# A two-layer decoder step on eight cores: the latent scaled on ScalarE, its weight row folded into the eviction, two tile turns and one row turn moved up, the key roots in two parts

## The chip, the cores and the metric

The program runs on all eight NeuronCores of one Trainium2 chip (two dies of four cores). Every core runs the same instructions on its own rows. The metric is the device time of the slowest core in microseconds (us); before the change the median of three runs is 912.41 us (911.7 to 914.2).

The engines are called by the profile's names: PE is TensorE (matmuls; PEld its weight loads), DVE is VectorE, ACT is ScalarE, POOL is GpSimd, SP is the engine that issues most DMAs.

## What is computed

One inference step of two layers for 512 prompt positions and eight decode sequences. Layer 0 mixes tokens by multi-head latent attention, layer 1 by a gated short convolution; each layer has a SwiGLU block before and one after its mixer. Only the projection of layer 0's attention and its keys matter here:

```python
def mla_project(h, pos, w_dq, q_a_norm, w_uq, w_dkv, kv_a_norm, q_norm):
    cq = rmsnorm(h @ w_dq, q_a_norm)
    q = jnp.einsum('btr,rhd->bthd', cq, w_uq)
    q = rmsnorm(concat(q[..., :128], rope(q[..., 128:], pos)), q_norm)
    kv = h @ w_dkv
    lat = rmsnorm(kv[..., :256], kv_a_norm)      # the latent
    kr = rope(kv[..., 256:], pos)                # its rotary part
    return q, lat, kr

def mla_keys(lat, kr, w_uk, k_norm):             # for prompt rows and for cached rows
    k_nope = jnp.einsum('...c,chd->...hd', lat, w_uk)
    return rmsnorm(concat(k_nope, broadcast(kr)), k_norm)
```

Scores are then q times k, with softmax and values by `lat` itself (the decode side takes its latents from a paged cache of 2048 positions).

## The kernel before, in words

**Stages.** Each core first runs the first SwiGLU block for all rows (stage A), then stage B, the attention of layer 0, and then stage C: the second block, the whole of layer 1, for its own 64 rows, two rows ahead of them and one decode row (R = 67). Weights come as a stream of 1 MB units through SP (`load_units`, L409); every unit is cut in two pieces, and each piece is split into a high half by ACT (`split_hi`, L457) and a rest by DVE (`split_lo`, L464), so that three matmuls give a product of full precision. A unit is loaded when the unit before it in its slot has been split, and the first units of stage C also wait for points of stage B: the last key product, the decode values.

**Order.** Nothing is scheduled by a planner. Each engine has one queue, written by hand (`stage_B_pe`, `stage_B_act`, `stage_B_dve`, `stage_B_pool`), and semaphores between them. An instruction that waits holds all that stands behind it on its engine.

**Stage B.** There are five row tiles of 128 (NT = 5; tile 4 holds the core's own rows, MAIN = 4) and 16 tiles of the cache, together 21 key tiles. In the order of the PE queue:

- `latents_pe` (L1198) gives h @ w_dkv in four parts (two before and two behind the four products of w_dq); ahead of the last part stand the turn of `cq` (L1240, waits for DVE's `cq`, L1466) and the turn of the core's own rows `x_own` (L1245, 8 transposes).
- DVE evicts each tile's product to `kv_nat` (L1474) times the row's 1/rms of x, `st[S_X]`; ACT has squared it before (L1373). The root of the latent's own norm (R_LAT) follows when all five are there, and then DVE writes `lat` = `kv_nat` x root x weight row `kv_row` (`norm_latent`, L1449, five times).
- POOL rotates the rotary part of the five tiles (L1591 to L1596) and releases `kr_made`.
- `query_pe` (L1064) makes the query in six pieces j = 0 to 5. Piece j waits for `split_lo(UQ + j)`. ACT squares the three finished blocks (L1383), DVE rotates and reduces them (L1591 to L1498) and takes the root R_Q through ACT.
- A key tile i is **turned** in three steps: `turn_pe(i)` (L990) transposes the latent (L1006) and its rotary part (L1007) into one PSUM bank, `turn_act(i)` (L1009) copies it out rounded, `turn_dve(i)` (L1018) takes the rest. There is one bank, so `turn_pe(i)` waits for `turn_dve(i - 1)`.
- `keys_pe(n)` (L1024) makes the key product of tile n, 12 matmuls for the prompt tiles, 18 and a small one from tile 4 on; `ksq_act` squares it, `kss_dve` sums it.
- Ahead of tile 4's keys stand the 16 products of the query with `w_uk` (L1270; its transpose `wukT` is loaded by POOL, L1617), which ACT and DVE split into `qa_hi` and `qa_lo` (L1405, L1517).
- In the loop over tiles 4 to 20 the prompt's scores and softmax are done a step at a time beside the keys (`softmax_pe`, `softmax_act`, `softmax_dve`; step x of `TURNS_S` in iteration n with x = 2(n - 6) or 2(n - 6) + 1).
- At the end stand the values (L1096), the reciprocal and root of the cached tiles' norms (`rec(R_C)`, `root(R_C)`), which DVE applies to the decode scores `scd`, their maximum (L1289, L1291), exp, the decode values (L1297) and the output products (L1309, L1325).

ACT's functions come from tables, and only one set is in place: sqrt from the start of stage B, exp from the first exp of the softmax, sqrt again by a one-column `warm` at L1423, exp again at L1425.

Of the kernel before, what the change touches and what calls it, by code (L numbers as in the profile page):

```python
# [181 lines left out]
class Chain:  # L182
# [5 lines left out]
    def link(self, ins):  # L188
        self.n += 1
        ins.then_inc(self.sem, 1)  # L190
        self.eng.wait_ge(self.sem, self.n)


def build(nc, a, out):
    ctx = ExitStack()
    AREA = 12384
    with ctx:
# [730 lines left out]
        R_X, R_CQ, R_LAT, R_Q, R_K, R_C = range(6)  # L928
# [289 lines left out]
        def stage_B_pe(pe):  # L1218
# [18 lines left out]
            latents_pe(pe, 2)  # L1237
            pe.wait_ge(cq_ready, 1)
# [4 lines left out]
            pe.wait_ge(xstat_read, 1)  # L1243
            for k in range(KD):
                mm = nc.tensor.transpose(ps[0:R, X_BANK[k // 4], k % 4 * P:(k % 4 + 1) * P], x_own[:, k, :], ident[:])  # L1245
            mm.then_inc(xrow_turned, 1)
            latents_pe(pe, 3)

            for j in range(6):
                query_pe(pe, j)  # L1250
            turn_pe(pe, 0)
# [13 lines left out]

            pe.wait_ge(wukT_in, 16)
# [5 lines left out]
            turn_pe(pe, MAIN)  # L1272
# [73 lines left out]
        def stage_B_act(act):  # L1346
# [33 lines left out]
            nc.scalar.copy(ident_r[:], ident[:])  # L1380
            for i, j in enumerate(UQ_BLOCK):
                act.wait_ge(piece_used, UQ + 2 * i + 2)
                nc.scalar.activation(q_sq[0:R, j * 512:(j + 1) * 512], ps[0:R, U_BANK[j], :], ACT.Square).then_inc(q_sq_made, 1)  # L1383
            turn_act(act, 0)
            turn_act(act, 1)
            ksq_act(act, 0)
            turn_act(act, 2)
            root(act, R_Q, qss[0:R, 2, :], qss[0:R, 3, :], ATTN_SCALE ** 2)
# [12 lines left out]
            nc.scalar.copy(qrd[:], qT_r[:, :, NQ])  # L1401
            act.wait_ge(qa_prod, 1)
# [6 lines left out]
            turn_act(act, MAIN)  # L1409
            ksq_act(act, MAIN - 1)  # L1410
            for n in range(MAIN, NKT):
# [8 lines left out]
                if n == NT:  # L1420
                    root(act, R_K, rk[:, 0:NT, :], rkt[:, 0:NT, :])
                softmax_act(act, 2 * (n - SOFT_FROM) + 1)
            nc.scalar.activation(warm[:, 1:2], ones[:, 0:1], ACT.Sqrt)  # L1423
            root(act, R_C, rk[:, NT:, :], rkt[:, NT:, :])
# [15 lines left out]
        def stage_B_dve(dve, step):  # L1440
# [7 lines left out]
            def norm_latent(t):  # L1448
                nc.vector.scalar_tensor_tensor(out=lat[:, t, :], in0=kv_nat[:, t, 0:CL], scalar=st[:, S_LR, t:t + 1],  # L1449
                                               in1=kv_row[:], op0=ALU.mult, op1=ALU.mult).then_inc(lat_made, 1)  # L1450

# [31 lines left out]
            for t in range(2, NT):  # L1483
                norm_latent(t)
# [677 lines left out]
```

## Time and profile before

| | us |
|---|---|
| median of three runs | 912.41 |
| the profiled execution, its own time | 914.31 |
| its span on the slowest core (core 1) | 912.7 |
| PE busy in the span | 860.2 (94%) |
| DVE busy | 696.0 (76%) |
| ACT busy | 515.6 (56%) |
| POOL busy | 237.7 (26%) |

The span runs from the first to the last instruction; 1.6 us of the profiled execution lie around it. The chain that ended last is PE for 74%, and 7% each for DVE and for "issue" (an engine that waits for nothing the profile shows). Stage B lies between 384 and 562 us of the span. A busy share near 100% in one stage says that the engine sets the pace there; a bracket behind a row of the timeline says how long the engine sat idle before it, and which instruction ended the wait.

### The profile page before, as it was taken

To read this page: it belongs to the slowest core of one execution; us is meant where nothing else is said; L and a number is where in the kernel's file an instruction comes from. 1 tells how busy PE (TensorE), PEld (TensorE's weight loads), DVE (VectorE), ACT (ScalarE), POOL (GpSimd) and SP (SyncE) were. 2 spreads that over 40 slices of the span, in tenths; PEclk is the share of its full clock that TensorE was granted. 3 is DMA by queue.
4 is the path that set the end of the run, shared out by engine and by line. 5 is a ranking of instruction groups with operands and counts; after the bars stand their busy time and mean duration, and the time that the engine had idled before them with its cause. 6 is when DMAs were issued, how large, how long until landed. Compare 5 with 4: busy or idle time off the path is not lost.

```text
span 912.7 us, 17308 instructions; the slowest of 8 cores (905.6 to 912.7 us)
## 1 busy us (share of the span) xinstructions
PE 860.2 (94%) x5450; PEld 700.1 (77%) x5450; DVE 696.0 (76%) x787; ACT 515.6 (56%) x722; POOL 237.7 (26%) x214
## 2 busy tenths in 40 slices
PE   5979999999999999997999989999999998979998
PEld 4879899999999999985888856556655675545656
DVE  4788968969967765977565735898879987859986
ACT  5643453543553454573542415978687777748784
POOL 4953614605622440943000002000200002740000
PEclk9999999999999999999999989999999999989999
DMA  8314223222324214376112059999999999999970
GB/s 251 109 47 139 70 88 122 88 99 94 122 88 139 94 59 134 122 248 241 47 48 93 1 176 327 290 338 344 344 335 339 343 344 335 341 345 345 323 297 13
DMA packets 27889, 176.10 MB, mean 193 GB/s; under 512 B 4080, under 2 KB 4746, under 8 KB 8732
## 3 DMA queue, kind: packets, MB, share of 16 engines
q1 hardware_dynamic: 27084, 170.18, 55.4%
q0 software_dynamic: 720, 4.82, 1.5%
q8 instruction: 49, 0.80, 0.3%
q14 instruction: 36, 0.29, 0.1%
HBM read 174.63 MB, written 0.37 MB: 192 GB/s over the span
## 4 chain that ended last, share of the span: by engine, by line
PE 74%; issue 7%; DVE 7%; POOL 5%; ACT 4%; DMA 1%; DVEq 0%; SPq 0%; ACTq 0%; POOLq 0%
PE ps L1711 13%; PE ps L1325 11%; PE ps L505 10%; PE ps L1714 7%; PE ps L514 6%; PE ps L515 6%; PE ps L516 6%; PE ps L1044 5%; PE ps L1336 1%; ACT w_hi L457 1%; DVE w_lo L464 1%; DMA xT<-in_xT 1%; DVE down_t L893 1%; POOL uT L1961 1%; PE ps L980 1%
## 5 line engine op out<-in xcount | busy, mean ns | idle before, releaser
L464 DVE TENSOR_TENSOR w_lo<-raw,w_hi 128x1024 fp32r<-128x1024 f32 (+2 forms) x214 | 256.2, 1216 | 64.5 <-ACT w_hi L457 63.1
L457 ACT CAST w_hi<-raw 128x1024 fp32r<-128x1024 f32 (+2 forms) x220 | 202.4, 935 | 105.2 <-PE ps L505 41.9
L464 DVE TENSOR_TENSOR w_lo<-raw_c,w_hi 128x1024 fp32r<-128x1024 f32 x112 | 131.6, 1228 | 8.1 <-ACT w_hi L457 6.3
L1711 PE MATMUL ps<-w_hi,hc_hi 128*67 128x512 f32 (+1 forms) x336 | 125.8, 379 | 7.3 <-ACT hc_hi L1678 3.8
L1711 PE MATMUL ps<-w_lo,hc_hi 128*67 128x512 f32 (+1 forms) x336 | 125.1, 377 | 0.0
L457 ACT CAST w_hi<-raw_c 128x1024 fp32r<-128x1024 f32 x114 | 114.2, 1049 | 10.4 <-PE ps L1325 8.0
L1714 PE MATMUL ps<-w_hi,hc_lo 128*67 128x512 f32 (+1 forms) x336 | 97.6, 377 | 2.0 <-DVE hc_lo L1693 2.0
L514 PE MATMUL ps<-h_hi,w_hi 128*128 128x258 f32 x304 | 86.5, 284 | 0.2 <-DVE gate_t L823 0.2
L515 PE MATMUL ps<-h_lo,w_hi 128*128 128x258 f32 x304 | 86.5, 284 | 0.0
L516 PE MATMUL ps<-h_hi,w_lo 128*128 128x258 f32 x304 | 86.4, 284 | 0.0
L514 PE MATMUL ps<-mix_hi,w_hi 128*128 128x258 f32 x228 | 65.4, 287 | 9.6 <-ACT ps L733 9.4
L1711 PEld LDWEIGHTS ps<-w_hi,hc_hi 128*67 128x67 f32 x336 | 46.2, 137 | 36.2 <-issue 12.3
L655 POOL TENSOR_TENSOR raw<-raw 128x512 f32<-128x512 f32 x19 | 29.1, 1530 | 150.7 <-DMA raw<-in_stream 83.1
L1714 PEld LDWEIGHTS ps<-w_hi,hc_lo 128*67 128x67 f32 x336 | 45.4, 137 | 29.8 <-issue 3.3
L505 PE MATMUL ps<-g_hi,w_hi 128*128 128x258 f32 x332 | 66.8, 282 | 0.0
L505 PE MATMUL ps<-g_lo,w_hi 128*128 128x258 f32 x332 | 66.8, 282 | 0.0
L505 PE MATMUL ps<-g_hi,w_lo 128*128 128x258 f32 x332 | 66.8, 282 | 0.0
L1711 PEld LDWEIGHTS ps<-w_lo,hc_hi 128*67 128x67 f32 x336 | 46.2, 138 | 24.2
L515 PE MATMUL ps<-mix_lo,w_hi 128*128 128x258 f32 x228 | 64.7, 284 | 0.0
L516 PE MATMUL ps<-mix_hi,w_lo 128*128 128x258 f32 x228 | 64.5, 283 | 0.0
L514 PEld LDWEIGHTS ps<-h_hi,w_hi 128*128 128x128 f32 x304 | 58.0, 191 | 0.4 <-issue 0.4
L516 PEld LDWEIGHTS ps<-h_hi,w_lo 128*128 128x128 f32 x304 | 58.0, 191 | 0.0
(368 smaller groups left out, 1869.7 us busy)
## 6 DMA issues: line engine op xcount, KB each, us to landing
raw<-in_stream SPq DMA_DIRECT2D x69, 1024.0 KB, 11.3
raw_c<-in_stream SPq DMA_DIRECT2D x57, 1024.0 KB, 15.6
raw_k<-in_stream SPq DMA_DIRECT2D x10, 1024.0 KB, 14.8
raw_s<-in_stream SPq DMA_DIRECT2D x10, 1024.0 KB, 14.5
raw<-in_stream SPq DMA_DIRECT2D x14, 512.0 KB, 4.4
raw<-in_stream SPq DMA_DIRECT2D x10, 640.0 KB, 3.9
xT<-in_xT SPq DMA_DIRECT2D x4, 516.0 KB, 9.3
wukT<-in_w_ukT POOLq DMA_DIRECT2D x1, 1024.0 KB, 10.2
```

The source lines that it names most:

```text
L457: nc.scalar.copy(kept(q)[0], raw_piece(q)).then_inc(hi_made, 1)
L464: nc.vector.tensor_tensor(lo, raw_piece(q), hi, ALU.subtract).then_inc(lo_made, 1)
L505: mm = nc.tensor.matmul(ps[:, b0 + b, 0:HALF], x, y[:, b * HALF:(b + 1) * HALF], start=s, stop=e)
L514: nc.tensor.matmul(o, wh, mh(k), start=fresh and k == 0, stop=False, skip_group_check=not fresh)
L515: nc.tensor.matmul(o, wh, ml(k), start=False, stop=False, skip_group_check=not fresh)
L516: mm = nc.tensor.matmul(o, wl, mh(k), start=False, stop=k == KH - 1, skip_group_check=not fresh)
L655: nc.gpsimd.tensor_tensor(half_of(0, 1), g1, u1, ALU.add)
L893: nc.vector.scalar_tensor_tensor(out=two(down_t[:]), in0=slot(q), scalar=0.5, in1=two(inv[:]), op0=ALU.mult, op1=ALU.mult).then_inc(job_re ...
L1044: mm = nc.tensor.matmul(ps[:, b + i, 0:w], x[:, c, :], m[:, c, i * w:(i + 1) * w], start=s, stop=last)
L1325: mm = nc.tensor.matmul(ps[0:R, b, :], x, w[:, q % NW, i * 512:(i + 1) * 512], start=first, stop=False)
L1711: nc.tensor.matmul(o, hc_hi[:, k, :], m, start=start, stop=False)
L1714: mm = nc.tensor.matmul(o, hc_lo[:, k, :], piece(q, k % kk, w)[0], start=False, stop=k == KD - 1)
```

## The change

The parts of the change:

1. The latent's weight row goes into DVE's eviction to `kv_nat` (one instruction of 256 columns with the row and one of 64 without it, in place of one of 320), and the scaling by the root goes from DVE to ACT (`norm_latent` becomes an ACT copy with a scale, five times), between the query's squares and tile 0's and 1's turns. The copy of `ident_r` and the root R_Q move on ACT, the root ahead of the first key square.
2. On PE the turn of `x_own` goes ahead of the turn of `cq`, and tile 0's turn ahead of the last query piece.
3. Tile 4's turn goes ahead of the products with `w_uk` on PE, ahead of `qa_hi` on ACT and ahead of `qa_lo` on DVE.
4. Exp's table is fetched by a `warm` column ahead of the first softmax exp, sqrt's by one behind the square of tile 19.
5. The roots of the cached keys are taken in two parts: tiles 5 to 19 (120 columns) before tile 20's sum, and tile 20 alone (8 columns) behind it.

```diff
@@ stage_B_pe
             latents_pe(pe, 2)
+            pe.wait_ge(xstat_read, 1)
+            for k in range(KD):
+                mm = nc.tensor.transpose(ps[0:R, X_BANK[k // 4], k % 4 * P:(k % 4 + 1) * P], x_own[:, k, :], ident[:])
+            mm.then_inc(xrow_turned, 1)
             pe.wait_ge(cq_ready, 1)
...
             mm.then_inc(cq_turned, 1)
 
-            pe.wait_ge(xstat_read, 1)
-            for k in range(KD):
-                mm = nc.tensor.transpose(ps[0:R, X_BANK[k // 4], k % 4 * P:(k % 4 + 1) * P], x_own[:, k, :], ident[:])
-            mm.then_inc(xrow_turned, 1)
             latents_pe(pe, 3)
 
             for j in range(6):
+                if j == 5:
+                    turn_pe(pe, 0)
                 query_pe(pe, j)
-            turn_pe(pe, 0)
...
             keys_pe(pe, 2)
 
+            turn_pe(pe, MAIN)
             pe.wait_ge(wukT_in, 16)
...
             mm.then_inc(qa_prod, 1)
-            turn_pe(pe, MAIN)
             keys_pe(pe, MAIN - 1)
@@ stage_B_act
             split_hi(act, UQ + 5)
-            nc.scalar.copy(ident_r[:], ident[:])
-            for i, j in enumerate(UQ_BLOCK):
+            act.wait_ge(root_made, R_LAT + 1)
+
+            def norm_latent(t):
+                act.wait_ge(kv_made, t + 1)
+                nc.scalar.activation(lat[:, t, :], kv_nat[:, t, 0:CL], ACT.Copy, scale=st[:, S_LR, t:t + 1]).then_inc(lat_made, 1)
+
+            def square_query(i):
+                j = UQ_BLOCK[i]
                 act.wait_ge(piece_used, UQ + 2 * i + 2)
...
+            norm_latent(0)
+            square_query(0)
+            norm_latent(1)
+            square_query(1)
             turn_act(act, 0)
+            for t in range(2, NT):
+                norm_latent(t)
+            square_query(2)
             turn_act(act, 1)
+            nc.scalar.copy(ident_r[:], ident[:])
+            root(act, R_Q, qss[0:R, 2, :], qss[0:R, 3, :], ATTN_SCALE ** 2)
             ksq_act(act, 0)
             turn_act(act, 2)
-            root(act, R_Q, qss[0:R, 2, :], qss[0:R, 3, :], ATTN_SCALE ** 2)
...
             nc.scalar.copy(qrd[:], qT_r[:, :, NQ])
+            turn_act(act, MAIN)
             act.wait_ge(qa_prod, 1)
...
-            turn_act(act, MAIN)
             ksq_act(act, MAIN - 1)
...
+                if 2 * (n - SOFT_FROM) + 1 == TURNS_S.index(("max", 0)):
+                    nc.scalar.activation(warm[:, 3:4], ones[:, 0:1], ACT.Exp)
+                if n == NKT - 2:
+                    nc.scalar.activation(warm[:, 1:2], ones[:, 0:1], ACT.Sqrt)
                 softmax_act(act, 2 * (n - SOFT_FROM) + 1)
-            nc.scalar.activation(warm[:, 1:2], ones[:, 0:1], ACT.Sqrt)
-            root(act, R_C, rk[:, NT:, :], rkt[:, NT:, :])
+            root(act, R_C, rk[:, NT:NKT - 1, :], rkt[:, NT:NKT - 1, :])
+            root(act, R_L, rk[:, NKT - 1:, :], rkt[:, NKT - 1:, :])
@@ stage_B_dve
-            def norm_latent(t):
-                nc.vector.scalar_tensor_tensor(out=lat[:, t, :], in0=kv_nat[:, t, 0:CL], scalar=st[:, S_LR, t:t + 1],
-                                               in1=kv_row[:], op0=ALU.mult, op1=ALU.mult).then_inc(lat_made, 1)
...
-                nc.vector.tensor_scalar(kv_nat[:, t, :], ps[:, 1 + t, 0:KVW], st[:, S_X, t:t + 1], None, ALU.mult).then_inc(kv_made, 1)
+                nc.vector.scalar_tensor_tensor(out=kv_nat[:, t, 0:CL], in0=ps[:, 1 + t, 0:CL], scalar=st[:, S_X, t:t + 1],
+                                               in1=kv_row[:], op0=ALU.mult, op1=ALU.mult)
+                nc.vector.tensor_scalar(kv_nat[:, t, CL:KVW], ps[:, 1 + t, CL:KVW], st[:, S_X, t:t + 1], None, ALU.mult
+                                        ).then_inc(kv_made, 1)
             split_lo(dve, UQ + 3)
             rec(R_LAT, st[:, S_T, :], st[:, S_LAT, :], 1.0 / CL)
-            dve.wait_ge(kv_made, NT)
             split_lo(dve, UQ + 4)
-            dve.wait_ge(root_made, R_LAT + 1)
-            norm_latent(0)
-            norm_latent(1)
             split_lo(dve, UQ + 5)
-            for t in range(2, NT):
-                norm_latent(t)
...
             kss_dve(dve, 1)
+            turn_dve(dve, MAIN)
             dve.wait_ge(qa_hi_made, 1)
...
-            turn_dve(dve, MAIN)
             kss_dve(dve, MAIN - 2)
...
+            def rec_keys(index, first, end):
+                dve.wait_ge(kss_made, end)
+                tiles = rkt[:, first:end, :]
+                link(nc.vector.tensor_tensor(tiles, kss[:, first:end, :],
+                                             krss[:, first:end].unsqueeze(2).to_broadcast([P, end - first, H]), ALU.add))
+                rec(index, tiles, tiles, 1.0 / HD)
+
+            rec_keys(R_C, NT, NKT - 1)
             keep_scores(NKT - 1)
             kss_dve(dve, NKT - 1)
-            dve.wait_ge(kss_made, NKT)
...
+            rec_keys(R_L, NKT - 1, NKT)
 
-            dve.wait_ge(root_made, R_C + 1)
+            dve.wait_ge(root_made, R_L + 1)
```

Where the instructions stand. On ACT, from the split of the last query piece on (`w_hi`; `lat` is the scaled latent, `q_sq` the query's squares, `krT` and `latT_hi` a tile's turn), before:

```order
L457 CAST w_hi<-raw 128x1024
L1380 CAST ident_r<-ident 128x128
L1383 ACTIVATE q_sq<-ps 67x512 x3
L1015 COPY krT<-ps 64x128
L1016 CAST latT_hi<-ps 128x256
L1015 COPY krT<-ps 64x128
L1016 CAST latT_hi<-ps 128x256
L1056 ACTIVATE ksq<-ps 128x1024
```

and with the change:

```order
L457 CAST w_hi<-raw 128x1024
L1385 ACTIVATE lat<-kv_nat,st 128x256
L1390 ACTIVATE q_sq<-ps 67x512
L1385 ACTIVATE lat<-kv_nat,st 128x256
L1390 ACTIVATE q_sq<-ps 67x512
L1015 COPY krT<-ps 64x128
L1016 CAST latT_hi<-ps 128x256
L1385 ACTIVATE lat<-kv_nat,st 128x256 x3
L1390 ACTIVATE q_sq<-ps 67x512
L1015 COPY krT<-ps 64x128
L1016 CAST latT_hi<-ps 128x256
L1401 CAST ident_r<-ident 128x128
```

Two scalings stand ahead of tile 0's turn and three between it and tile 1's; the third query square now stands behind tile 0's turn.

On DVE, from the root's reciprocal of the latent to the first rotation of the query (`w_lo` are splits), before:

```order
L1446 RECIPROCAL st<-st 128x5
L464 TENSOR_TENSOR w_lo<-raw,w_hi 128x1024
L1449 SCALAR_TENSOR_TENSOR lat<-kv_nat,st,kv_row 128x256 x2
L464 TENSOR_TENSOR w_lo<-raw,w_hi 128x1024
L1449 SCALAR_TENSOR_TENSOR lat<-kv_nat,st,kv_row 128x256 x3
L1591 TENSOR_TENSOR rope_t<-ps,cosr 67x256
```

and with the change:

```order
L1466 RECIPROCAL st<-st 128x5
L464 TENSOR_TENSOR w_lo<-raw,w_hi 128x1024 x2
L1610 TENSOR_TENSOR rope_t<-ps,cosr 67x256
```

The five instructions on `lat` are gone from this queue, and nothing stands in their place.

On PE, around the last query piece (the matmuls of w_hi and w_lo with cqT), before:

```order
L980 MATMUL ps<-w_hi,cqT_hi 67x512
L981 MATMUL ps<-w_lo,cqT_hi 67x512
L982 MATMUL ps<-w_hi,cqT_lo 67x512
L1006 MATMUL ps<-ident,lat 128x128 x2
L1007 MATMUL ps<-ident,kr 64x128
L1006 MATMUL ps<-ident,lat 128x128 x2
L1007 MATMUL ps<-ident,kr 64x128
```

and with the change:

```order
L1006 MATMUL ps<-ident,lat 128x128 x2
L1007 MATMUL ps<-ident,kr 64x128
L980 MATMUL ps<-w_hi,cqT_hi 67x512
L981 MATMUL ps<-w_lo,cqT_hi 67x512
L982 MATMUL ps<-w_hi,cqT_lo 67x512
L980 MATMUL ps<-w_hi,cqT_hi 67x512
L981 MATMUL ps<-w_lo,cqT_hi 67x512
L982 MATMUL ps<-w_hi,cqT_lo 67x512
L1006 MATMUL ps<-ident,lat 128x128 x2
L1007 MATMUL ps<-ident,kr 64x128
```

The last query piece (six matmuls) now stands between the turns of tiles 0 and 1.

## Rows read from the trace of the kernel before

**Rows 1.** The head of the profile's page: span and the eight cores.

```profile
span 912.7 us, 17308 instructions; the slowest of 8 cores (905.6 to 912.7 us)
```

**Rows 2.** Busy time by stretch: PE, PEld, DVE, ACT, POOL; granted clock; DMA share; GB/s.

```profile
422.50:426.00 3.50, 3.02 (x9) 2.54 (x10) 2.19 (x7) 0.53 (x2) 0.00 (x0) 0.52 1.02 351
531.60:535.20 3.60, 3.60 (x9) 2.35 (x8) 1.37 (x4) 0.32 (x1) 0.00 (x0) 0.53 0.93 314
545.20:552.20 7.00, 7.00 (x32) 6.21 (x32) 0.87 (x2) 0.76 (x2) 0.00 (x0) 0.51 0.95 324
584.00:604.00 20.00, 20.00 (x91) 11.98 (x90) 18.63 (x19) 16.14 (x18) 0.00 (x0) 1.00 1.00 331
```

**Rows 3.** Timeline of PE, 404 to 443 us: start, duration, instruction, idle before.

```profile
404.28 0.44 PE L1240 MATMUL ps<-ident,cq 67*128 67x67 f32 x4 [0.81 <-DVE cq L1466]
404.55 1.04 PE L1245 MATMUL ps<-ident,x_own 128*67 128x128 f32 x8
...
418.00 0.42 PE L980 MATMUL ps<-w_hi,cqT_hi 128*67 128x512 f32 x1 [1.10 <-DVE w_lo L464]
...
422.98 0.66 PE L1006 MATMUL ps<-ident,lat 128*128 128x128 f32 x2 [3.08 <-DVE latT_lo L1021]
...
427.47 0.38 PE L1006 MATMUL ps<-ident,lat 128*128 128x128 f32 x2
...
431.41 0.68 PE L1258 MATMUL ps<-ident,q_sb 67*128 67x67 f32 x8 [0.65 <-DVE q_sb L1507]
...
435.51 3.68 PE L1270 MATMUL ps<-qT_n,wukT 128*128 128x67 f32 x32
...
442.93 0.41 PE L1006 MATMUL ps<-ident,c_lat 128*128 128x128 f32 x2 [0.62 <-DVE latT_lo L1021]
```

**Rows 4.** Timeline of DVE, 414 to 436 us.

```profile
414.95 1.43 DVE L1449 SCALAR_TENSOR_TENSOR lat<-kv_nat,st,kv_row 128x256 f32<-128x256 f32 x2
...
417.77 1.73 DVE L1449 SCALAR_TENSOR_TENSOR lat<-kv_nat,st,kv_row 128x256 f32<-128x256 f32 x3
419.43 0.41 DVE L1591 TENSOR_TENSOR rope_t<-ps,cosr 67x256 f32<-67x256 f32 x1
...
424.45 0.20 DVE L1446 RECIPROCAL qss<-qss 67x8 f32<-67x8 f32 x1
...
435.67 0.43 DVE L1021 TENSOR_TENSOR latT_lo<-ps,latT_hi 128x256 fp32r<-128x256 f32 x1 [2.55 <-ACT latT_hi L1016]
```

**Rows 5.** Timeline of ACT, 406 to 420 us.

```profile
406.99 0.48 ACT L1373 ACTIVATE lat<-ps,st 128x256 f32<-128x256 f32 x1
...
414.00 1.05 ACT L457 CAST w_hi<-raw 128x1024 fp32r<-128x1024 f32 x1
...
419.67 0.59 ACT L1383 ACTIVATE q_sq<-ps 67x512 f32<-67x512 f32 x1 [3.44 <-PE ps L982]
```

**Rows 6.** Timeline of POOL: the rotation's last step, the issue of w_uk's transpose; its landing.

```profile
416.05 0.72 POOL L1596 TENSOR_TENSOR kr<-kr_t 128x160 f32<-128x160 f32 x1
...
418.38 0.61 POOL L1617 DMA_DIRECT2D wukT<-in_w_ukT  x1
...
wukT<-in_w_ukT POOLq DMA_DIRECT2D x1, 1024.0 KB, 10.2
```

**Rows 7.** Timelines of ACT and of PE at the first softmax exp.

```profile
504.00 1.28 ACT L1153 ACT_TABLE_LOAD   x1 [0.90 <-DVE sc L1185]
505.30 1.09 ACT L1153 ACTIVATE sc<-sc 128x1056 f32<-128x1056 f32 x1
...
507.58 0.41 PE L1006 MATMUL ps<-ident,c_lat 128*128 128x128 f32 x2 [1.07 <-DVE ct_lo L1021]
```

**Rows 8.** Timelines of DVE and of PE behind the last key tile.

```profile
527.22 0.95 DVE L1446 RECIPROCAL rkt<-rkt 128x128 f32<-128x128 f32 x1
...
530.14 0.27 PE L1289 MATMUL ps<-ident,dd 128*8 128x128 f32 x1 [0.83 <-DVE dd L1556]
...
531.27 0.35 PE L1291 MATMUL ps<-dd,ones 8*128 8x8 f32 x2 [0.86 <-DVE dd L1559]
```

More of the change, by code:

```diff
@@ L927, in build @@
         S_X, S_XR, S_LAT, S_LR, S_CQ, S_CR, S_T = range(7)
-        R_X, R_CQ, R_LAT, R_Q, R_K, R_C = range(6)
+        R_X, R_CQ, R_LAT, R_Q, R_K, R_C, R_L = range(7)
         X_BANK = (7, 0)
@@ L1545, in stage_B_dve @@
                     nc.vector.tensor_reduce(krss[:, NT:], rope_sq.rearrange("p (t c) -> p t c", t=PAGES), AX.X, ALU.add)
+            def rec_keys(index, first, end):
[5 more added lines that the diff above has]
+            rec_keys(R_C, NT, NKT - 1)
             keep_scores(NKT - 1)
             kss_dve(dve, NKT - 1)
-            dve.wait_ge(kss_made, NKT)
-            link(nc.vector.tensor_tensor(rkt[:, NT:, :], kss[:, NT:, :], krss[:, NT:].unsqueeze(2).to_broadcast([P, PAGES, H]), ALU.add))
-            rec(R_C, rkt[:, NT:, :], rkt[:, NT:, :], 1.0 / HD)
-            dve.wait_ge(root_made, R_C + 1)
+            rec_keys(R_L, NKT - 1, NKT)
+            dve.wait_ge(root_made, R_L + 1)
             dve.wait_ge(scd_kept, NKT - MAIN)
```

## The prediction

> **What bounds the kernel now.** I read the page's head, then the busy time by stretch, then the timelines of PE, DVE and ACT over stage B, where every edit lies. The span is 912.7 us on core 1, and the other cores end up to 7.1 us earlier [rows 1]. In stage C PE is busy 20.00 of 20 us [rows 2], and nothing is edited there: what stage B gives back early should come out at the end almost whole. In stage B PE waits, and each wait is short and has one releaser: 0.81 us for the query latent `cq`, 1.10 us for the split of the last query piece, 3.08 us for tile 0's rest, 0.65 us for the scaled query, 0.62 us for tile 4's rest [rows 3], 1.07 us at the first exp [rows 7], 0.83 and 0.86 us behind the last key tile [rows 8]. Two stretches of PE's work behind such waits run at a granted clock of 0.52 and 0.53, near the lower of the two levels (1.2 GHz of 2.4) [rows 2]; the first follows the idle of 3.08 us, the second the two waits of 0.83 and 0.86.
>
> So the question is which of these waits go, what takes their place, and whether the clock stays up.
>
> **The turn of x_own moved up.** PE waits 0.81 us for `cq`, and then turns `cq` and `x_own`, the latter 1.04 us long [rows 3]. The turn of `x_own` needs nothing new, so it fills the idle. The last latents begin about 0.8 us earlier, and what hangs on them: the five squares and evictions, ACT's splits of the last query pieces, the latent's root. The eviction in two parts I cost at nothing: 256 and 64 columns for 320; even at 0.1 us more for each of five tiles it is 0.5 us on DVE, and the splits behind it wait for ACT's.
>
> **The scaling off DVE.** Five scalings hold DVE 1.43 us and, from 417.77 to 419.43, 1.66 us [rows 4]: together 3.1 us that stand ahead of the query's rotation, and the rotation stands ahead of tile 0's rest, which ends PE's wait at 422.98 [rows 3]. Without them, and with 0.8 us from above, tile 1's turn starts at 422.98 - 3.9 = 419.1 us instead. Ends of the range: the rotation now begins while POOL still rotates. POOL's last step before the release ended at 416.77 [rows 6]; the two scalings beside POOL took 0.72 us each, the three behind it 0.58 [rows 4], a quarter less, so what DVE does in the 3.5 us from 419.43 to 422.98 can stretch by up to 0.9. Nothing below zero: nothing is added on DVE there. I take 0.1 us, since four of the rotation's operands come from PSUM, unlike the scaling's; 419.2.
>
> Is it then ACT that is late? The splits end near 414.00 + 1.05 - 0.8 = 414.25 [rows 5]. A scaling of 128x256 with a pointer on ACT is nearest to the square of that size, 0.48 us [rows 5]; the upper end is the cast of 1024 columns from SBUF, 1.05 us [rows 5]. Ahead of tile 1's copies stand five scalings, three squares of 0.59 us [rows 5] and tile 0's copies (half a us), 2.3 us and five times the scaling. At 0.48 us ACT is through with them at 419.0, before tile 1's turn is done on PE (419.2 and its 0.6). It sat idle 3.44 us there before [rows 5], so it has the room. At 1.05 us each it is through at 421.8, 2.0 us too late. The Trainium skill, page ScalarE: Activation LUTs, section Rules for kernel authors, says to do a multiplication on VectorE and not on ScalarE; by that rule this part of the change would be a loss, and it is the last rival below. Here the square's 0.48 us on ACT [rows 5] stands against 0.58 to 0.72 us for the scaling on DVE [rows 4], so the trace does not bear the rule out at this place.
>
> **Tile 0's turn ahead of the last query piece.** The piece waited 1.10 us for a split [rows 3] that stood behind two scalings on DVE; now it is behind none. In front of it is a new wait, for POOL's rotated part: 416.77 - 0.8 = 416.0 us [rows 6]. PE was through the first five pieces at 418.00 - 1.10 = 416.9 [rows 3] and now is at 416.1 to 416.4, so this wait is short. Piece and turn took 422.98 - 3.08 - 418.00 = 1.9 us [rows 3]; they end near 418.2, before the 419.2 at which tile 1's turn can start. PE's idle falls from 3.08 to about 1.0 us.
>
> An idle of 1.10 us was there before, at 418.00, and the clock did not fall in it; the stretch at 0.52 begins with the work behind the 3.08 us [rows 2, 3]. So I expect the full clock. Tile 1's turn with tile 0's keys then takes what the next pair takes: 431.41 - 0.65 - 427.47 = 3.29 us instead of 427.47 - 422.98 = 4.49 [rows 3]: 1.2 us.
>
> **The query's root ahead of the first key square.** PE waited 0.65 us for the scaled query [rows 3]. The reciprocal stood ready at 424.65 [rows 4], but the root was queued on ACT behind a key square that waits for PE. Now it is ahead of it, and the query is ready during tile 1's keys: 0.65 us.
>
> **Tile 4's turn ahead of the w_uk products.** PE's wait of 0.62 us [rows 3] goes. But the turn needs tile 3's rest, which ends at 435.67 + 0.43 = 436.10 [rows 4], while PE was free at 435.51 [rows 3]: a new wait of 0.6 us ahead of the products, with all of PE's queue behind it. Zero, give or take 0.2. The products also need w_uk's transpose. POOL issued its load at 418.38, 10.2 us before it landed [rows 6]; 0.8 us earlier it lands at 427.8, and the products come near 435.51 - 5.1 = 430.4 us. A margin of 2.6 us is left.
>
> First sum: 3.8 + 1.2 + 0.65 + 0, some 5.6 us at tile 4's keys.
>
> **The loop.** The table load of 1.28 us began only when the scores came, after 0.90 us of idle; exp followed 0.02 us behind the load, and PE then waited 1.07 us [rows 7]. Loaded at 503.1, with some 0.2 for the one column, exp starts at 504.5 to 504.6 instead of 505.30: 0.8 us, at most the 1.07. The Trainium skill, ScalarE: Activation LUTs, section What ACT_TABLE_LOAD costs, gives 2.66 us for a switch with its drain; by that exp would start at 506.0 and this step would cost 0.7 us. Here the row shows 1.28 and 0.02, so the figure is not met.
>
> **The tail.** The reciprocal of 128 columns took 0.95 us [rows 8], one of 8 columns 0.20 [rows 4]; with the sum and the root some 1.0 us less on DVE's chain. The other 120 columns are done while tile 20's keys are squared (DVE idles there). PE can use only the 0.83 us that it waited at 530.14 [rows 8]: 0.8. Sqrt's table is loaded while ACT waits for keys. The wait of 0.86 stays.
>
> With one wait of 0.86 us instead of two I expect that the second stretch, 3.60 us at 0.53, runs at full clock: 3.60 x (1 - 0.53) = 1.7 us. The third, 7.00 us at 0.51 [rows 2], stays.
>
> **Sum:** 5.6 + 0.8 + 0.8 + 1.7 = 8.9 us. The profiled execution took 914.31 us, its span 912.7 with 1.6 around it, and stands 1.9 above the median of 912.41. Taken off its own time that is 905.4, off the median **903.5 us**.
>
> **The rivals.**
>
> - The clock falls all the same, behind the remaining 1.0 us or the remaining 0.86. For it: the second stretch followed waits of under 1 us each [rows 2, 8], and the slowest of eight cores counts. Against: the 1.10 us at 418.00. It takes back 1.2, 1.7 or 2.9 us: 904.7 to 906.4.
> - DVE is slower beside POOL, or ACT's scalings cost up to 1.05 us: 0.9 to 2.0 us back, 904.4 to 905.5.
> - The weight stream sets the end: DMA is busy 1.00 of the time in stage C [rows 2]. Against: PE is busy all of it as well. Its first loads there wait for the last key product, which moves by 5.6 + 0.8 us: 912.4 - 6.4 = 906.0.
> - The clock does better: the third stretch goes too, with the waits ahead of it now at other moments: 7.00 x 0.49 = 3.4 us more, 900.1.
> - No change: the gain of the first sum is eaten by ACT's queue, as below, at about 2 us a scaling: 912.4 + 2.6 - 3.3 = 911.7.
> - Slower: ACT's queue becomes the bound. At X us a scaling, tile 1's copies can begin at 414.25 + 2.3 + 5X; before they could behind the turn of 422.98 and its 0.66 [rows 3], near 423.9. From X = 1.5 on the first sum is a loss, and against the other 3.3 us of gain it is slower by over 2.7 us (0.3%, below) from X = 2.7: at 3 us, 912.4 + 7.6 - 3.3 = 916.7. The rows speak against it: 0.48 and 1.05 us [rows 5]. The Trainium skill's rule on multiplications named above (ScalarE: Activation LUTs, Rules for kernel authors) points this way.
>
> That the change does not do what it says is excluded by the order shown above.
>
> **The numbers.** A measurement of this kernel tells about 0.3% from no change, 2.7 us. Chances: the forecast 0.52; the clock falls 0.20; DVE or ACT a little late 0.09; the stream 0.05; the third stretch 0.06; no change 0.04; slower 0.04. Faster by over 0.3%: 0.92; within: 0.04; slower: 0.04. The range goes from the third stretch's 900.1, 900.0, to 908.0, the clock's 906.4 with some of the late engines' cost on top; it leaves out the last two cases and the corners, some 0.15.
>
> **What would show it.** Right: the turn of `x_own` directly behind the latents with no 0.81 us; PE's idle before tile 1's turn near 1.0 us with the clock at 1.00 behind it; no wait before the query's turn; a new wait of about 0.6 us before tile 4's turn; exp's load ahead of the wait; no idle before the decode maximum's transpose and the clock up behind it. Wrong: scalings of over 0.8 us on ACT, tile 1's turn later than 420.5 us on a core that reaches the latents as core 1 did, a clock near 0.5 behind either wait, or an end of stage B that is 8 us earlier with an end of the kernel that is not.

## The result, and the profile after

The changed kernel takes 0.9884 of the time before, 95% interval 0.9867 to 0.9901: 901.5 us at the 912.06 us that the kernel before took beside it (four runs). The forecast was 903.5 us. Two of its four runs took 903.13 and 901.42 us; the other two (916.94 and 944.53 us), two of ten later ones (917.47 us, left out of their ratio, and 914.22 us, counted in it) and some experiments lost time on a die or a chip with a lower granted clock, so that only stage lengths ahead of stage C (a to d, below) are compared for such runs. The ten later runs gave 0.9919 (0.9893 to 0.9945), the last experiment below; without the 914.22 us, the mean of the eight that remain is 903.8 us, 0.9905.

The head of the page after, the busy times of its engines and its chain of waits by engine; the profiled execution took 903.13 us:

```profile
span 901.6 us, 17326 instructions; the slowest of 8 cores (896.9 to 901.6 us)
...
PE 858.8 (95%) x5450; PEld 700.2 (78%) x5450; DVE 693.7 (77%) x790; ACT 517.7 (57%) x729; POOL 238.0 (26%) x214
...
PE 81%; POOL 5%; DVE 4%; issue 4%; ACT 3%; DMA 1%; SPq 0%; DVEq 0%; ACTq 0%; POOLq 0%
```

The slowest core is now core 4. Its `cq` starts on DVE at 401.95 us, that of [rows 3] on core 1 at 403.39: 1.44 us have to be added to a time of after before it is laid beside one of before.

The busy time by stretch, after, at the three places of [rows 2] that ran near half clock, and in stage C (columns as there; the clock is the last but two):

```profile
418.10:424.50 6.40, 6.40 (x32) 5.19 (x33) 5.05 (x12) 2.89 (x9) 1.13 (x2) 1.00 1.01 366
523.00:526.60 3.60, 3.56 (x16) 2.28 (x17) 2.15 (x6) 0.32 (x1) 0.00 (x0) 1.00 0.94 344
535.00:542.00 7.00, 7.00 (x36) 6.02 (x36) 0.87 (x2) 0.76 (x2) 0.00 (x0) 0.59 0.96 308
576.00:596.00 20.00, 20.00 (x92) 12.00 (x90) 18.65 (x18) 16.10 (x18) 0.00 (x0) 1.00 1.00 337
```

The first and the second stretch, 0.52 and 0.53 in [rows 2], run at 1.00; the third is still there; stage C is as full as it was.

The timeline of PE after, which answers to [rows 3]:

```profile
401.87 1.03 PE L1240 MATMUL ps<-ident,x_own 128*67 128x128 f32 x8
402.84 0.44 PE L1244 MATMUL ps<-ident,cq 67*128 67x67 f32 x4
...
408.27 0.42 PE L980 MATMUL ps<-w_hi,cqT_hi 128*67 128x512 f32 x1 [0.54 <-DVE kv_nat L1492]
...
415.79 0.41 PE L1006 MATMUL ps<-ident,lat 128*128 128x128 f32 x2 [0.44 <-POOL kr L1615]
...
418.10 0.41 PE L1006 MATMUL ps<-ident,lat 128*128 128x128 f32 x2 [0.42 <-DVE latT_lo L1021]
...
421.31 0.38 PE L1006 MATMUL ps<-ident,lat 128*128 128x128 f32 x2
...
424.41 0.66 PE L1259 MATMUL ps<-ident,q_sb 67*128 67x67 f32 x8
...
429.44 0.41 PE L1006 MATMUL ps<-ident,lat 128*128 128x128 f32 x2 [0.78 <-DVE latT_lo L1021]
...
429.79 3.69 PE L1272 MATMUL ps<-qT_n,wukT 128*128 128x67 f32 x32
```

The waits of 0.81, 1.10, 3.08, 0.65 and 0.62 us are gone. In their place stand 0.54, 0.44, 0.42 and 0.78 us: two at the first query piece and at tile 0's turn that were not there before, one ahead of tile 1's turn, one ahead of tile 4's. Tile 1's turn starts at 418.10 (419.54 in the time of before; the forecast was 419.2), and tile 2's follows 3.21 us later instead of 4.49.

What ends these waits, in the timelines of DVE, of ACT and of POOL after, which answer to [rows 4], [rows 5] and [rows 6]:

```profile
406.30 0.47 DVE L1490 SCALAR_TENSOR_TENSOR kv_nat<-ps,st,kv_row 128x256 f32<-128x256 f32 x1
406.69 0.27 DVE L1492 TENSOR_SCALAR kv_nat<-ps,st 128x64 f32<-128x64 f32 x1
406.88 0.47 DVE L1490 SCALAR_TENSOR_TENSOR kv_nat<-ps,st,kv_row 128x256 f32<-128x256 f32 x1
...
415.53 0.42 DVE L1614 TENSOR_TENSOR q_sb<-rope_t 67x256 f32<-67x256 f32 x1
415.88 0.94 DVE L1615 TENSOR_TENSOR q_sb<-rope_t 67x256 f32<-67x256 f32 x1
...
417.33 0.41 DVE L1021 TENSOR_TENSOR latT_lo<-ps,latT_hi 128x256 fp32r<-128x256 f32 x1
```

```profile
412.56 0.51 ACT L1385 ACTIVATE lat<-kv_nat,st 128x256 f32<-128x256 f32 x1
...
413.44 0.50 ACT L1385 ACTIVATE lat<-kv_nat,st 128x256 f32<-128x256 f32 x1
...
416.83 1.31 ACT L1385 ACTIVATE lat<-kv_nat,st 128x256 f32<-128x256 f32 x3
```

```profile
409.45 1.61 POOL L1610 TENSOR_TENSOR kr_t<-kv_nat,cosr 128x160 f32<-128x160 f32 x1 [10.68 <-DVE kv_nat L1492]
...
415.13 0.52 POOL L1615 TENSOR_TENSOR kr<-kr_t 128x160 f32<-128x160 f32 x1
415.79 0.74 POOL L1633 TENSOR_TENSOR kr_t<-kr 128x320 f32<-128x320 f32 x1
```

The first step of POOL's rotation in the kernel before:

```profile
411.46 0.52 POOL L1591 TENSOR_TENSOR kr_t<-kv_nat,cosr 128x160 f32<-128x160 f32 x1 [11.25 <-DVE kv_nat L1474]
```

A scaling on ACT takes 0.50 us. The chain to tile 1's turn still runs through DVE, now without the scalings: the rotation's last step took 0.94 us, its twin ahead of it 0.42, and it lies beside POOL's 0.74 us of 415.79. It does so on all eight cores. POOL's own rotation was not quicker but slower: 6.20 us (409.45 to 415.65) for 5.31 before (411.46 to 416.77).

At the first exp and behind the last key tile, the timelines of ACT, DVE and PE after, which answer to [rows 7] and [rows 8]:

```profile
496.46 1.28 ACT L1439 ACT_TABLE_LOAD   x1
497.76 0.20 ACT L1439 ACTIVATE warm<-ones 128x1 f32<-128x1 f32 x1
497.87 1.07 ACT L1153 ACTIVATE sc<-sc 128x1056 f32<-128x1056 f32 x1
```

```profile
516.39 0.90 DVE L1466 RECIPROCAL rkt<-rkt 128x120 f32<-128x120 f32 x1
...
519.61 0.20 DVE L1466 RECIPROCAL rkt<-rkt 128x8 f32<-128x8 f32 x1
```

```profile
500.13 0.41 PE L1006 MATMUL ps<-ident,c_lat 128*128 128x128 f32 x2 [0.31 <-DVE ct_lo L1021]
...
521.91 0.27 PE L1290 MATMUL ps<-ident,dd 128*8 128x128 f32 x1
523.04 0.36 PE L1292 MATMUL ps<-dd,ones 8*128 8x8 f32 x2 [0.86 <-DVE dd L1578]
...
533.83 0.26 PE L1303 MATMUL ps<-ident,mx 8*128 8x8 f32 x2 [0.99 <-DVE mx L1594]
534.52 1.75 PE L1310 MATMUL ps<-oL,wuv 128*128 128x67 f32 x14 [0.44 <-DVE oL L1596]
```

The wait of 1.07 us at the exp is 0.31 now, the one of 0.83 us ahead of the decode maximum is gone, the one of 0.86 stays, and the two of 0.99 and 0.44 us ahead of the third stretch are as they were.

**By stage, on all eight cores.** One core can mislead, so the lengths between five marks of the traces follow, for the experiments too: from `cq` on DVE to the query's turn (a), to the products with `w_uk` (b), to the decode maximum's transpose (c), to the decode output's transpose (d), and from the output products to the start of the second block's last row products (e). In us:

| | a | b | c | d | e |
|---|---|---|---|---|---|
| before | 28.0-28.4 (26.9 on core 6) | 4.1 | 94.6-94.7 | 13.5-13.6 (11.9 on cores 0, 7) | 111.4 (108.2 core 0, 113.0 core 7) |
| after | 22.4-22.6 | 5.4 | 92.1-92.2 | 11.9 | 111.4 (108.2 cores 1, 7; 113.0 core 3) |

By the medians of the eight cores: 5.9 less in a, 1.3 more in b (tile 4's turn and its wait, which stood in c before), 2.5 less in c, 1.6 less in d: 8.8 us before rounding. The forecast's sum was 8.9.

### The profile page after: what moved, and what is told of

Read it like the earlier page. It is cut to its first block, busy times and chain, and to the rows that moved or that the text cites. A ratio compares the mean times of both kernels' runs of the same rounds, so it can differ in the third digit from the quotient of the medians.

```text
span 901.6 us, 17326 instructions; the slowest of 8 cores (896.9 to 901.6 us)
## 1 busy us (share of the span) xinstructions
PE 858.8 (95%) x5450; PEld 700.2 (78%) x5450; DVE 693.7 (77%) x790; ACT 517.7 (57%) x729; POOL 238.0 (26%) x214
## 4 chain that ended last, share of the span: by engine, by line
PE 81%; POOL 5%; DVE 4%; issue 4%; ACT 3%; DMA 1%; SPq 0%; DVEq 0%; ACTq 0%; POOLq 0%
PE ps L1730 14%; PE ps L505 13%; PE ps L1326 11%; PE ps L1733 7%; PE ps L514 7%; PE ps L515 7%; PE ps L516 7%; PE ps L1044 5%; PE ps L1337 1%; ACT w_hi L457 1%; DMA xT<-in_xT 1%; PE ps L980 1%; PE ps L982 1%; PE ps L981 1%; POOL uT L1980 1%
## 5 line engine op out<-in xcount | busy, mean ns | idle before, releaser
L1730 PEld LDWEIGHTS ps<-w_hi,hc_hi 128*67 128x67 f32 x336 | 46.5, 138 | 34.6 <-issue 10.6
```

What stands on the lines that cost most here:

```text
L1730: nc.tensor.matmul(o, hc_hi[:, k, :], m, start=start, stop=False)
```

## The experiments

**The clock, 1: the roots in two parts alone, in the kernel before.**

```diff
+                if n == NKT - 2:
+                    nc.scalar.activation(warm[:, 1:2], ones[:, 0:1], ACT.Sqrt)
                 softmax_act(act, 2 * (n - SOFT_FROM) + 1)
-            nc.scalar.activation(warm[:, 1:2], ones[:, 0:1], ACT.Sqrt)
-            root(act, R_C, rk[:, NT:, :], rkt[:, NT:, :])
+            root(act, R_C, rk[:, NT:NKT - 1, :], rkt[:, NT:NKT - 1, :])
+            root(act, R_L, rk[:, NKT - 1:, :], rkt[:, NKT - 1:, :])
...
+            rec_keys(R_C, NT, NKT - 1)
             keep_scores(NKT - 1)
             kss_dve(dve, NKT - 1)
...
+            rec_keys(R_L, NKT - 1, NKT)
```

The early load of sqrt's table comes with it.

> The kernel before, with only the key roots taken in two parts and sqrt's table fetched behind tile 19's square. Lengths are compared per core, between marks on TensorE and VectorE. Theory (the clock follows the waits): the decode maximum's transpose comes 0.8 us earlier after the query-with-w_uk products, and the stretch from it to the decode output's transpose is 11.9 us on all eight cores, where before six of eight had 13.5: 0.8 + 1.7 = 2.5 us in all on those cores, median near 910. Rival (the lower clock there has another cause than the two waits, the weight stream or the shape of the matmuls): 0.8 us alone, and six of eight cores keep 13.5 us.

Ratio 0.9976 (0.9965 to 0.9987). Length c 93.8 to 93.9, 0.8 less; length d 11.9 on all eight cores, where it had been 13.5 on six. The stretch behind the one wait that is left, by the windows of this kernel:

```profile
529.30:532.90 3.60, 3.60 (x17) 2.28 (x18) 2.15 (x6) 0.32 (x1) 0.00 (x0) 1.00 1.01 412
```

With 0.83 us of idle ahead of the 0.86, the clock fell on six cores of eight; without, on none. Both terms of the tail, forecast at 0.8 and 1.7 us, come from this part alone: 0.8 and 1.6 by the medians.

**The clock, 2: the idle ahead of tile 1's turn filled, in the kernel before.** The matmuls' result is read by nobody.

```diff
             turn_pe(pe, 0)
+            for n in range(3):
+                nc.tensor.matmul(ps[:, CQT_BANK, :], ones[0:R, :], x_row[0:R, 0:512], start=True, stop=True)
             for n in range(2):
```

> The kernel before, with three matmuls whose result nobody reads put into TensorE's 3.08 us of idle ahead of tile 1's turn; no wait is removed. Theory (the idle lets the clock fall): granted clock 1.00 behind it on all cores, and the query latent to the query's turn takes 26.9 us, as before only on core 6, where the other seven took 28.0 to 28.5; every other length as before. Rival (the keys were slow for another reason, such as the loads that land then): 28.4 us as before.

Length a 26.7 to 26.9 on all eight cores. The fillers on PE, the idle that remains, and the window behind it:

```profile
417.84 2.74 PE L1253 MATMUL ps<-x_row,ones 67*128 67x512 f32 x6
...
421.08 0.41 PE L1006 MATMUL ps<-ident,lat 128*128 128x128 f32 x2 [0.51 <-DVE latT_lo L1021]
```

```profile
421.10:424.30 3.20, 3.20 (x16) 2.56 (x17) 1.66 (x6) 0.53 (x2) 0.00 (x0) 1.00 0.96 372
```

The turn stands 18.7 us behind that of `cq`, as in [rows 3]. So the first slow stretch came from PE's idle, and cost 1.5 us by the medians, beside the idle itself.

**The clock, 3: the third stretch, in the changed kernel.** Two unread matmuls ahead of the waits of 0.99 and 0.44 us.

```diff
+            nc.tensor.matmul(ps[:, D_BANK, :], ones[0:R, :], x_row[0:R, 0:512], start=True, stop=True)
             pe.wait_ge(od_made, 1)
...
+            nc.tensor.matmul(ps[:, D_BANK, 0:256], ones[0:R, :], x_row[0:R, 0:256], start=True, stop=True)
             pe.wait_ge(wuv_in, 16)
```

> The changed kernel, with one matmul of 512 columns and one of 256 whose results nobody reads put into TensorE's two idles (0.99 and 0.44 us) around the decode output's transpose. Theory (idle lets the clock fall): the output products and what follows run at full clock on all eight cores, 108.3 us to the end of the output projection's mark on every core where six of eight had 111.3 to 113.1; the slowest core gains some 3 us, near 898.5 against 901.5. Rival (the narrow products of 8 and 67 columns let it fall, not the idle): 111.4 us on most cores as before, and no gain or a loss of some tenths.

Length e is 108.2 on all eight cores, against 111.4 to 113.0 on six of eight; ratio to the kernel before 0.9874 (0.9857 to 0.9890), median 900.73 us. The time expected was 898.5 us, 3 us off the 901.5 of the first measurement; against the 0.9905 of the later runs, 0.9874 is 2.8 us less. The timeline of PE on core 5, and its window:

```profile
533.32 0.28 PE L1304 MATMUL ps<-ident,mx 8*128 8x8 f32 x2
533.53 0.70 PE L1307 MATMUL ps<-x_row,ones 67*128 67x256 f32 x2
534.07 3.73 PE L1312 MATMUL ps<-oL,wuv 128*128 128x67 f32 x32
```

```profile
534.00:541.00 7.00, 7.00 (x49) 5.66 (x48) 1.44 (x3) 2.15 (x4) 0.00 (x0) 1.00 0.84 267
```

The transposes still come when DVE lets them; only the clock behind them differs.

**The scaling on DVE again,** all else of the change kept (the eviction in one piece).

```diff
-            for t in range(2, NT):
-                norm_latent(t)
             square_query(2)
...
+            dve.wait_ge(root_made, R_LAT + 1)
+            norm_latent(0)
+            norm_latent(1)
             split_lo(dve, UQ + 5)
+            for t in range(2, NT):
+                norm_latent(t)
```

> The changed kernel, with the eviction whole and the five scalings back on VectorE, behind the splits as in the kernel before; every other part of the change stays. Theory (the scalings on VectorE were the wait): the query latent to the query's turn takes 3.1 us more than the changed kernel's 22.4, and 1.2 to 1.5 more where the clock falls behind the longer idle: 25.5 to 27.0. Rival (the gain came from the order on TensorE and of ScalarE's root, not from VectorE's queue): 22.4 to 23.

Length a 26.4 to 27.6, 3.9 to 5.1 more (by the medians 4.2), on two cores above the expected 27.0; one run took 908.45 us. Tile 1's turn and tile 2's on PE, core 1:

```profile
420.48 0.66 PE L1006 MATMUL ps<-ident,lat 128*128 128x128 f32 x2 [3.40 <-DVE latT_lo L1021]
...
425.11 0.38 PE L1006 MATMUL ps<-ident,lat 128*128 128x128 f32 x2
```

The wait is 3.0 us longer than the changed kernel's 0.42. The one of 0.44 us at tile 0's turn is gone in exchange, and the turn of tile 1 comes 2.6 us later behind `cq`: 18.8 us against 16.1. The pair behind it takes 4.63 us instead of 3.21, at a granted clock of 0.65 (5.71 us on core 4). This is the change's largest part: 2.6 us of delay, and 1.4 or more of clock.

**The turn of x_own back behind cq's.**

```diff
             latents_pe(pe, 2)
-            pe.wait_ge(xstat_read, 1)
-            for k in range(KD):
-                mm = nc.tensor.transpose(ps[0:R, X_BANK[k // 4], k % 4 * P:(k % 4 + 1) * P], x_own[:, k, :], ident[:])
-            mm.then_inc(xrow_turned, 1)
             pe.wait_ge(cq_ready, 1)
```

The four lines stand behind the turn of `cq` instead.

> The changed kernel, with the turn of the core's own rows back behind the turn of the query latent. Theory: TensorE waits 0.8 us for the query latent again and everything up to tile 1's turn is 0.8 us later: 23.2 us from the query latent to the query's turn instead of 22.4. Rival (the dearer eviction and POOL's rotation set the start of the queries, not the last latents): 22.4 to 22.7.

Length a 23.2 to 23.4: 0.8 us more, as by the theory.

**Tile 0's turn back behind the last query piece.**

```diff
             for j in range(6):
-                if j == 5:
-                    turn_pe(pe, 0)
                 query_pe(pe, j)
+            turn_pe(pe, 0)
```

> The changed kernel, with tile 0's turn back behind the last query piece. Theory (the turn must be done before VectorE is through with the rotation): tile 0's rest comes when TensorE has done the last piece and ScalarE its copies; the piece starts at 415.3 instead of 416.1 and the turn 1.4 us behind it, so tile 0's rest is ready 0.4 to 0.8 us later than now: 22.8 to 23.2 us from the query latent to the query's turn instead of 22.4. Rival (VectorE is late anyway): 22.4, no difference.

Length a 22.9 to 23.1: 0.5 to 0.6 us more. Tile 1's turn on PE, core 4, and the window behind it:

```profile
420.25 0.41 PE L1006 MATMUL ps<-ident,lat 128*128 128x128 f32 x2 [1.50 <-ACT lat L1384]
```

```profile
420.25:423.45 3.20, 3.20 (x15) 2.53 (x16) 2.13 (x7) 1.63 (x6) 1.13 (x2) 1.00 0.99 361
```

PE's waits join to one of 1.50 us, and the clock holds behind it. The bracket names the scaling that ended last, but this turn needs only the second one, done long before; what it waited for is tile 0's rest on DVE, which ended at 419.89, 0.36 us ahead of the turn, as in the changed kernel (417.74 and 418.10).

**The price of the eviction in two parts.**

```diff
-                nc.vector.scalar_tensor_tensor(out=kv_nat[:, t, 0:CL], in0=ps[:, 1 + t, 0:CL], scalar=st[:, S_X, t:t + 1],
-                                               in1=kv_row[:], op0=ALU.mult, op1=ALU.mult)
-                nc.vector.tensor_scalar(kv_nat[:, t, CL:KVW], ps[:, 1 + t, CL:KVW], st[:, S_X, t:t + 1], None, ALU.mult
-                                        ).then_inc(kv_made, 1)
+                nc.vector.tensor_scalar(kv_nat[:, t, :], ps[:, 1 + t, 0:KVW], st[:, S_X, t:t + 1], None, ALU.mult).then_inc(kv_made, 1)
```

> The changed kernel, with the eviction as one instruction of 320 columns; the latent's weight row is left out of the computation. It prices what the eviction in two parts costs. Theory (0.11 us per tile on VectorE that only moves TensorE's and POOL's waits): the first query piece starts 0.4 to 0.5 us earlier and POOL's rotation with it, and tile 1's turn within 0.2 us of the changed kernel's, because VectorE's splits wait for ScalarE: 22.2 to 22.4 us from the query latent to the query's turn. Rival (the eviction is on the path): 21.9 or less.

Length a 22.3 to 22.6, between 0.2 less and 0.1 more. The first query piece starts 0.1 us earlier at most, not the expected 0.4 to 0.5. On PE, core 7, two waits of this part:

```profile
412.75 0.42 PE L980 MATMUL ps<-w_hi,cqT_hi 128*67 128x512 f32 x1 [0.38 <-DVE kv_nat L1490]
...
422.58 0.41 PE L1006 MATMUL ps<-ident,lat 128*128 128x128 f32 x2 [0.77 <-ACT lat L1385]
```

What PE no longer waits at the first query piece (0.38 for 0.54) and at tile 0's turn it waits again at tile 1's; there too it is tile 0's rest on DVE, ended at 422.18, that it waits for. The run changes one thing more. POOL's steps now lie elsewhere beside DVE's, and the two steps of the rotation share the delay differently:

```profile
420.32 0.59 DVE L1611 TENSOR_TENSOR q_sb<-rope_t 67x256 f32<-67x256 f32 x1
420.84 0.41 DVE L1612 TENSOR_TENSOR q_sb<-rope_t 67x256 f32<-67x256 f32 x1
```

So this price is that of the eviction and of the new moments together.

**Tile 4's turn back behind the products with w_uk** (on PE; ACT's and DVE's parts of it likewise).

```diff
-            turn_pe(pe, MAIN)
             pe.wait_ge(wukT_in, 16)
...
             mm.then_inc(qa_prod, 1)
+            turn_pe(pe, MAIN)
             keys_pe(pe, MAIN - 1)
```

> The changed kernel, with tile 4's turn back behind the products with w_uk, on all three engines. Theory (one wait was traded for another): the products start 1.2 us earlier after the query's turn (4.1 us instead of 5.4), and TensorE waits some 0.6 us ahead of the turn of tile 5; the sum up to the decode maximum is 97.5 us within 0.3, as in the changed kernel (5.4 + 92.1). Rival (this move gained as well): 0.6 to 1 us more, 98.1 to 98.5.

Lengths b and c 4.1 and 93.1, together 97.1 to 97.2; with the change 97.5 to 97.6. The move costs 0.4 us by the medians. The wait that it brings is 0.78 us, and the one that it takes away, ahead of the first cached tile's turn, 0.61 here. That is 0.2 us of it. A part of the rest lies behind the first cached tile's turn: tile 4's keys start 0.44 us behind it in this run (core 0) and 0.59 us in the changed kernel (core 4), where DVE ends the last split that they need (`wuk_lo`, L1534) only at 436.59.

```profile
432.81 0.41 PE L1006 MATMUL ps<-ident,c_lat 128*128 128x128 f32 x2 [0.61 <-DVE latT_lo L1021]
...
433.25 0.71 PE L1044 MATMUL ps<-wuk_hi,latT_hi 128*128 128x344 f32 x3
```

```profile
436.15 0.38 PE L1006 MATMUL ps<-ident,c_lat 128*128 128x128 f32 x2
...
436.74 0.72 PE L1044 MATMUL ps<-wuk_hi,latT_hi 128*128 128x344 f32 x3
```

**Exp's early table load left out.**

```diff
-                if 2 * (n - SOFT_FROM) + 1 == TURNS_S.index(("max", 0)):
-                    nc.scalar.activation(warm[:, 3:4], ones[:, 0:1], ACT.Exp)
```

> The change without the column that fetches exp's table early. Theory (the load of 1.28 us was on the path with 0.8 us of it): 0.8 us more between the w_uk products and the decode maximum, 92.9 us instead of 92.1. Rival 1 (the switch costs 2.66 us, and the wait that was left hides the rest): 0.3 us or less. Rival 2 (the wait of over 1 us ahead of tile 13's turn lowers the clock behind it): 2 us or more.

Length c 92.9 to 93.0 on all eight cores, 0.8 more: the theory.

**The change again, and a version that goes further:** the two fillers of the third experiment on the clock, and tile 4's turn back.

> The changed kernel again, beside the version below. Stage theory (the gain is the 9.0 us that the rows of stage B show): 0.990 of the time before, 0.988 to 0.992. Rival (a part of the measured gain of 1.16% came from stage A and C, and is there again): 0.987 to 0.988.

> The change, with unread matmuls ahead of the two waits around the turn of the decode output, and with tile 4's turn back behind the products with w_uk. Clock theory: the output products and what follows run at full clock on all eight cores, 108.2 us from them to the out-projection's last rows instead of 111.4; the move of the turn gives 0.3 more; together 3 to 3.5 us less than the changed kernel of this call. Rival (the slowest core is held by the weight stream or by another core): under 1 us less.

The changed kernel: 0.9919 (0.9893 to 0.9945), median 904.39 us of ten runs; lengths a to d as in its first profile, while e is 108.2 on four cores, where it was so on two. The 8.8 us of the stages leave 0.9904 of 912.4: the 0.9905 of the eight runs named with the result, inside this interval, and just outside the first, which rests on two runs; its 10.6 us did not come back. The further version: 0.9868 (0.9854 to 0.9883), median 900.21 us, 4.2 below the median of all ten and 3.5 below that of those eight (903.7); length e 108.2 on all cores, b and c together 97.1 to 97.2. It has the lowest median of these kernels. That tile 4's turn adds to the fillers (900.73 alone) is too small to be told from the times; only the stages show it.

## Why the prediction was right, and where it was off

The time came out 2.0 us below the forecast in the first measurement (901.5) and 1.5 above it in the second (0.9919 of 912.41 is 905.0; 903.7 by 0.9905), in its range each time. By its steps:

- **x_own, 0.8 us:** right, 0.8 by the experiment that turns it back, in which PE also waits at other places.
- **The scaling off DVE:** the direction and the size were right. ACT's 0.50 us sits at the lower end of the bounds, by the square's row, and ACT idled 1.74 us ahead of tile 0's copies. The Trainium skill's rule of doing a multiplication on VectorE (ScalarE: Activation LUTs, Rules for kernel authors), which it gives with a price per element in bf16, does not hold at this place, where the data is fp32: with the scaling on DVE length a is 3.9 to 5.1 us longer. The scarce thing was DVE's queue, not the price of one instruction.
- **Contention, taken as 0.1 us with 0.9 as the end:** mis-sized. One step, `q_sb` L1615, took 0.94 us beside POOL against 0.41 for the same step before, 0.5 us; it ended at 416.82, 0.29 us behind POOL's. It has two operands in SBUF; the four with an operand in PSUM took 0.41 us each beside POOL. In the run with the whole eviction POOL's instruction meets the step ahead instead: that one takes 0.59 us and ends 0.28 us behind POOL's (420.91 and 420.63), and the last step is back at 0.41. The forecast weighed the contention only on DVE's side. POOL's steps stretched as well (the first took 1.61 us for 0.52, beside a split of DVE's that ran to 410.66), and its rotation ended at 417.09 in the time of before, 1.1 us behind the forecast's 416.0: hence the wait of 0.44 us at tile 0's turn, which was to be short. The Trainium skill, SBUF — State Buffer, section SBUF: two separate sides, says that a VectorE instruction with two SBUF inputs and a GpSimd instruction that reads SBUF exclude each other for their whole length; 0.94 against 0.41 us agrees.
- **The eviction in two parts "at nothing":** as a price it is right to 0.2 us, as far as the experiment with the whole eviction tells: a tile takes 0.58 us (406.88 - 406.30), where two took 1.07 before. But the prediction had no wait at the first query piece, and there is one of 0.54 us, 0.38 of it with either form of the eviction: the last latents came 0.8 us earlier with the turn of x_own, and the last eviction ended only 0.6 us earlier (409.29 + 1.44 for 411.31).
- **Tile 1's turn at 419.2, the idle near 1.0 us:** 419.54, and 0.42 us, since 0.54 and 0.44 us were spent earlier.
- **The clock behind it, 1.2 us:** the mechanism is right, on all eight cores, and the filler in the kernel before shows that the idle was its cause. The size is too small: core 1, from which it was read, lost least of the seven cores whose clock fell. From tile 1's turn to tile 2's the medians of the eight cores are 4.8 us before and 3.2 after, 1.6 less.
- **The query's root, 0.65 us:** the wait is gone, and from tile 2's turn to the query's PE takes 0.84 us less (431.41 - 427.47 before, 424.41 - 421.31 after). No run turns this part back alone.
- **Tile 4's turn, zero give or take 0.2:** a loss of 0.4 us, outside what was allowed for it: a wait of 0.78 for the forecast's 0.6, and tile 4's keys, which then wait for DVE's split, were not in the forecast.
- **First sum, 5.6 us at tile 4's keys:** 5.2 between the two profiled cores (keys at 443.37 before; 436.74 + 1.44 = 438.18 after).
- **Exp, 0.8 us:** 0.8. The load ran 1.28 us and the column started 0.02 us behind it, so the 2.66 us that the Trainium skill gives for a switch (ScalarE: Activation LUTs, What ACT_TABLE_LOAD costs) is not met here either.
- **The tail, 0.8 and 1.7 us:** right, 0.8 and 1.6 by the lengths, both from the roots alone.
- **The third stretch stays:** it does on six cores of eight, the slowest among them; on cores 1 and 7 it is gone, as it was on core 0 before. In the second profile of the changed kernel it is gone on four cores, with the same waits ahead of it.
- **The rivals:** the clock did not fall behind the remaining waits; the weight stream did not set the end, since what stage B gave back arrived at the end: from the last mark of length e to the end of the span the cores took 255.1 to 257.2 us, where they took 255.8 to 257.6 before; ACT's queue did not become the bound.
- **The sum, 8.9 for 8.8 us:** closer than its terms. 0.4 us too little for the clock behind tile 1's turn and 0.2 for the query's root stand against 0.3 too much for when that turn starts and 0.4 for tile 4's turn; that they cancel is luck.

What stays open: the first measurement shows 1.8 us more than the stages by its ratio, and 1.0 by its medians (912.06 - 902.28). It rests on two runs, its two profiles differ by 1.4 us in when the slowest core begins stage B, and the second measurement does not repeat it; no run was made to settle it.

## What to carry to other kernels

Before moving an operation, ask which queue is short at that moment, not which engine is cheapest for it: 0.50 us on an idle ACT beat 0.58 to 0.72 on a DVE whose queue held PE up by 3 us. A wait on PE has two prices, the idle and the clock behind it; read both from the rows, and where an idle cannot be removed, unread matmuls in it give back the second (3.2 us or more of length e here, for two instructions, on each core where the clock had fallen). And a wait that an edit brings is best compared with the one it removes at the same place in one table over all cores: 0.78 for 0.61, and a tenth or two behind it, turned a step that looked free into a loss of 0.4.

## What the runs showed of the hardware

- The granted clock fell behind waits that are each under 1 us: 0.83 and 0.86 us near each other, on five and six of eight cores in the two profiles that have them, or 0.99 and 0.44 us, on four to eight of eight; behind one wait of 1.50 us, or of 0.86, it held on all eight by their lengths. On the other cores of the same execution the same waits left it at full speed (1.00 on core 7 after, with 0.99 and 0.44 us), and no row read here tells one from the other ahead of time.
- Two unread matmuls in waits of 0.99 and 0.44 us took the fall from all eight cores; the runs then also lay closer together (899.86 to 901.30 us in eight runs of the two kernels that have them).
- One DVE instruction with both inputs in SBUF took 0.94 us instead of 0.41 beside a POOL instruction of 0.74 us, on all eight cores and in both profiles of the changed kernel; DVE instructions of the same size with one input in PSUM took 0.41 us beside POOL.
